# Earlier loads around a gated recurrence, its stores on ScalarE's queue, and its decayed queries all on VectorE

## The chip, the cores and the metric

The program runs on one core of a Trainium2 chip. Its engines are TensorE (PE in the profile), VectorE (DVE), ScalarE (ACT), GpSimd (POOL) and SyncE (SP); each has its own instruction stream and they synchronise by semaphores. DMAs are issued by SP, ScalarE or POOL, and sixteen DMA engines move the bytes. The metric is the device time of one execution in microseconds, lower is better; the median of three runs stands for a kernel.

## The reference

One layer of a hybrid decoder on two groups of requests, a prompt of 1024 tokens and eight sequences of four new tokens, 1056 tokens in all. Cut to what the change touches:

```python
z = einsum('btd,de->bte', rmsnorm(x, norm1), w_in)      # one input projection
q, k_c, k_s, k_w, g_nsa, hq, hf, hi, hg, m_a, m_b = split(z)
o_a = gated sum of compressed, selected and window attention
# the gated recurrence (HGRN2), 4 heads, 128 keys x 128 values:
q = silu(hq) * 128 ** -0.5
f = lb + (1 - lb) * sigmoid(hf)
o, s_new = gla_scan(q, 1 - f, v=hi, log(f), s0)
o_b = rmsnorm(o, gnorm) * silu(hg)
x = x + (sigmoid(m_a) * (o_a @ w_proj_a) + sigmoid(m_b) * (o_b @ w_proj_b)) @ w_out
x = x + mixture_of_experts(rmsnorm(x, norm2))
```

`gla_scan` walks over the tokens in chunks. With `cum` the running sum of log f in a chunk, the output is `sum_s q_t k_s exp(cum_t - cum_s) v_s` over the earlier tokens of the chunk plus `q_t exp(cum_t)` times the state; the state is then multiplied by `exp(last)` and gets `k_s exp(last - cum_s) v_s` added.

## The kernel before

The program is a list of nine stages (`build`, line 3371). Each stage holds one program for each engine. A stage ends when all five engines have arrived (`emit`, line 172); after that VectorE first clears the semaphores of the stage before, one by one, while the other engines go on at once. Semaphores made with `own_sem` are not cleared and may be used across stages. All buffers are cut from one arena in SBUF. Six of the stages matter here, in this order.

**Projections** (`projections_stage`, line 838). Its third part, `columns_rotary` (line 494), multiplies 24 chunks of 128 output columns, two to a round, twelve rounds. For each chunk VectorE splits the weights into a high and a low half (lines 615, 617), one chunk ahead, TensorE does 72 products of 352 columns (lines 252 to 254) into three of six banks, and ScalarE copies the banks out (line 760) and stores them in `zT` (line 764). In the first nine rounds VectorE also rotates one tile of 128 tokens (`rotary`, line 619), which TensorE transposes at the end of the round and early in the next (lines 722 to 729), and ScalarE keeps and stores the results (lines 769 to 781).

Beside it, from the fourth round on, runs the preparation of the recurrence: eight items m, each one head and half of the prompt (512 tokens). All items use the same buffers: `fs`, `hq`, `key`, `cum`, and one `block`, which `recurrence_row` cuts into `ek`, `qh`, `qe`, `kl`, `near`, `R` and `last`. `sq` is another name of `cum`. Item m goes like this:

- POOL stores the block of item m-1 (line 548) once VectorE's factors of m-1 are done (`prep_done`), and then loads `fs` and `hq` of item m (lines 542, 543).
- ScalarE takes the sigmoids of both (lines 787, 788), then evicts the first third of its round, and takes the logarithm (line 797).
- VectorE's `differences` (line 645) builds `key`, multiplies `hq` by its sigmoid (line 654), scans the logarithms (line 656), and fills the block with differences of the sums. It does so after the round's second weight split, and before the round's rotary.
- ScalarE takes exponentials in place (lines 804 to 812).
- VectorE's `factors` (line 675) multiplies by keys and queries. It comes in the next round, between the two weight splits. Its last product (line 684) raises `prep_done`.

At its end POOL also multiplies the output gates by their sigmoid (`gate_rows`, line 558) in two halves: load (line 556), ScalarE's sigmoid (line 792, ahead of a round's evictions), product (line 560), store (line 562). Both halves use one buffer.

**Compression of the prompt** (`prompt_compress_stage`, line 1019). SP loads six parameter tensors (line 893) and four pieces of rows (line 1028); TensorE begins with line 900, once all six parameters are there. POOL has no program in it.

**Attention of the prompt** (`prompt_stage`, line 1105). POOL begins by clearing a buffer, numbering the cache's pages and issuing two indirect loads of 1 MB each for the next stage (`Ahead`, lines 1059 to 1102).

**Sample** (`sample_stage`, line 1546). Eight sequences of the second group, one after the other. The products of a sequence's hidden layer (`hidden`, line 1707) raise `x_used`; the part of a sequence that follows them runs beside the hidden layer of the next, and for the last sequence alone. SP stores each sequence's three branch results by six small DMAs (line 1644).

**Recurrence of the prompt** (`hgrn_prompt_stage`, line 2212). Eight tiles of 128 tokens. SP issues the loads of all tiles at the stage's start: the block rows (line 2230, 1458 KB) and values with gates (line 2231, 512 KB) of each, with a triangle between (line 2233). Then it stores the output of each tile (line 2236), and at last the state (line 2238). For each tile:

- the *decayed queries* (line 2246), one product of 128 x 384 for each head: heads 0 and 1 on VectorE, 2 and 3 on POOL;
- TensorE's `inside` (lines 2295, 2301): the part inside the tile, and the transposition of the keys (line 2308), copied by ScalarE (line 2262);
- VectorE's triangle mask (line 2352);
- TensorE's `outputs` (lines 2319, 2320) and the state's sum (line 2325);
- VectorE's state update, four instructions of line 2365;
- ScalarE's squares and root (lines 2268, 2272), VectorE's reciprocal (line 2369) and the four scaled outputs (line 2375). These go into one of two buffers, so line 2375 of tile i first waits for the store of tile i-2.

VectorE's order for tile i is: queries of tile i+2, state update of i, reciprocal and outputs of i, mask of i+2.

**Merge** (line 2384) reads the recurrence's outputs back and follows; two stages for the experts and the final sum come after it.

## Time and profile before

| | before |
|---|---|
| median of the runs shown | 2485.44 us |
| runs shown | 2481.20, 2485.44, 2491.33 us |
| the profiled execution, its own time | 2492.3 us |
| its span, first to last instruction | 2490.3 us |
| busy in it: PE, VectorE, ScalarE, POOL | 87%, 54%, 41%, 12% |
| mean granted clock of TensorE | 0.925 |

A granted clock of 1.00 is TensorE at 2.4 GHz, 0.50 is 1.2 GHz. All times in the rows below are from this one execution, in microseconds from its first instruction. Matmuls overlap, so the time from one start to the next is what one costs. Where a row of the timeline ends in brackets, these give the idle time of the engine just before, and what ended it. "SPq" and "ACTq" are the queues of SP and ScalarE issuing a DMA. A row of a stretch has its window and length, then the busy time (x instructions) of PE, PEld (the loading of weights into TensorE), VectorE, ScalarE, POOL, then the granted clock, the mean busy share of the DMA engines and the GB/s that they moved.

### The profile page before, as it was taken

What the parts mean: (1) busy time and instruction counts of PE and PEld (TensorE: products, weight loads), DVE (VectorE), ACT (ScalarE), POOL (GpSimd) and SP (SyncE); (2) the same over time, 40 slices, a digit from 0 to 9 for tenths busy, and PEclk for the clock granted to TensorE, in tenths of its full rate; (3) what the DMA queues carried; (4) which work ended last, traced back from release to release, by engine and by line L of the source; (5) the groups of instructions that cost most, each with busy time, mean ns of one, the idle gap of its engine ahead of it and who ended that gap; (6) DMA issues with size and microseconds to landing.
All of it is one profiled execution on the core that took longest, in us unless ns stands there. A gap on an engine that the chain in (4) does not pass through costs nothing.

```text
span 2490.3 us, 33247 instructions
## 1 busy us (share of the span) xinstructions
PE 2168.5 (87%) x12487; PEld 1664.1 (67%) x12487; DVE 1337.7 (54%) x2091; ACT 1010.5 (41%) x1323; POOL 296.0 (12%) x273
## 2 busy tenths in 40 slices
PE   7999999895999998999996589899249999999980
PEld 6899999895444445777774555455138888888860
DVE  4220246641566645555553424133449999999965
ACT  3111134441223233444441321034147878787842
POOL 0000000020122211111101110000111111111102
PEclk9999999996799999999996889899569999999995
DMA  4232345573400006445433653322079999999947
GB/s 165 100 143 65 116 153 195 194 259 93 189 13 5 9 5 254 179 169 230 167 131 125 227 161 91 138 101 101 19 303 416 410 415 411 418 413 415 411 163 312
DMA packets 114604, 490.67 MB, mean 197 GB/s; under 512 B 21568, under 2 KB 54256, under 8 KB 93544
## 3 DMA queue, kind: packets, MB, share of 16 engines
q1 hardware_dynamic: 71992, 329.17, 34.2%
q0 software_dynamic: 19408, 113.95, 11.9%
q10 hardware_dynamic: 23104, 46.20, 4.9%
q8 instruction: 65, 1.06, 0.2%
q14 instruction: 35, 0.29, 0.0%
HBM read 403.07 MB, written 93.09 MB: 199 GB/s over the span
## 4 chain that ended last, share of the span: by engine, by line
PE 62%; DMA 6%; DVE 6%; issue 2%; ACT 2%; POOL 1%; SPq 1%; ACTq 0%; DVEq 0%; POOLq 0%; PEldq 0%
PE ps L252 10%; PE ps L254 10%; PE ps L253 10%; PE ps L2701 5%; PE ps L2626 4%; PE ps L1343 3%; PE ps L1704 2%; PE ps L1325 2%; PE ps L1757 1%; PE ps L3120 1%; DMA arena<-scratch_zT 1%; PE ps L1355 1%; PE ps L1368 1%; DMA scratch_ob<-arena 1%; PE ps L1299 1%
## 5 line engine op out<-in xcount | busy, mean ns | idle before, releaser
L3252 DVE TENSOR_TENSOR e_low<-e_raw,e_high 128x2048 fp32r<-128x2048 f32 x192 | 430.4, 2283 | 55.7 <-ACT e_high L3190 55.7
L3190 ACT ACTIVATE e_high<-e_raw 128x2048 fp32r<-128x2048 f32 x192 | 356.8, 1912 | 18.9 <-ACT arena L3209 18.9
L252 PE MATMUL ps<-e_high,e_x_high 128*128 128x512 f32 x512 | 203.3, 397 | 10.1 <-DVE e_low L3252 7.5
L254 PE MATMUL ps<-e_high,e_x_low 128*128 128x512 f32 x512 | 200.9, 392 | 0.0
L253 PE MATMUL ps<-e_low,e_x_high 128*128 128x512 f32 x512 | 200.5, 392 | 0.0
L252 PE MATMUL ps<-h_high,wc_high 128*128 128x352 f32 x576 | 189.1, 328 | 10.3 <-DVE wc_low L617 9.0
L253 PE MATMUL ps<-h_low,wc_high 128*128 128x352 f32 x576 | 186.9, 324 | 0.0
L254 PE MATMUL ps<-h_high,wc_low 128*128 128x352 f32 x576 | 186.8, 324 | 0.0
L1407 ACT ACTIVATE arena<-ps 128x1024 f32<-128x1024 f32 x74 | 75.4, 1024 | 215.2 <-PE ps L1328 110.4
L252 PE MATMUL ps<-w_high,h_high 128*128 128x326 f32 (+1 forms) x432 | 149.1, 345 | 10.0 <-DVE w_low L351 5.0
L254 PE MATMUL ps<-w_high,h_low 128*128 128x326 f32 (+1 forms) x432 | 147.8, 342 | 0.0
L253 PE MATMUL ps<-w_low,h_high 128*128 128x326 f32 (+1 forms) x432 | 147.5, 341 | 0.0
L1999 DVE TENSOR_TENSOR s_x_low<-ps,s_x_high 128x512 fp32r<-128x512 f32 x128 | 88.1, 689 | 93.9 <-ACT s_x_high L1909 90.9
L2626 PE MATMUL ps<-arena 128*128 128x352 f32 x384 | 123.5, 483 | 9.1 <-DVE arena L2821 7.7
L2701 PE MATMUL ps<-arena 128*128 128x512 f32 x288 | 128.6, 601 | 3.1 <-POOL arena L2514 3.1
L252 PEld LDWEIGHTS ps<-e_high,e_x_high 128*128 128x128 f32 x512 | 97.3, 190 | 29.9 <-issue 10.7
L252 PEld LDWEIGHTS ps<-h_high,wc_high 128*128 128x128 f32 x576 | 109.3, 190 | 11.8 <-issue 8.3
L2626 PEld LDWEIGHTS ps<-arena 128*128 128x128 f32 x384 | 76.2, 201 | 55.2 <-issue 9.0
L252 PE MATMUL ps<-s_x_high,s_w_high 128*128 128x512 f32 (+1 forms) x256 | 111.6, 436 | 1.6 <-DVE s_x_low L1999 1.6
L1909 ACT ACTIVATE s_x_high<-ps 128x512 fp32r<-128x512 f32 x128 | 76.1, 596 | 88.2 <-PE ps L1704 88.2
L252 PE MATMUL ps<-e_high,e_hid_high 128*128 128x512 f32 x256 | 103.5, 404 | 8.3 <-DVE e_hid_low L3273 8.3
L254 PEld LDWEIGHTS ps<-e_high,e_x_low 128*128 128x128 f32 x512 | 96.7, 189 | 20.3
(535 smaller groups left out, 4391.7 us busy)
## 6 DMA issues: line engine op xcount, KB each, us to landing
e_raw<-in_w_gate SPq DMA_DIRECT2D x32, 2048.0 KB, 10.1
e_raw<-in_w_up SPq DMA_DIRECT2D x32, 2048.0 KB, 9.5
e_raw<-in_w_down SPq DMA_DIRECT2D x32, 2048.0 KB, 10.5
scratch_yb<-arena ACTq DMA_DIRECT2D x32, 512.0 KB, 11.1
scratch_zT<-arena ACTq DMA_DIRECT2D x24, 528.0 KB, 2.6
wc_raw<-in_w_cols SPq DMA_DIRECT2D x24, 512.0 KB, 5.8
scratch_hp<-arena POOLq DMA_DIRECT2D x8, 1458.0 KB, 6.8
arena<-scratch_hp SPq DMA_DIRECT2D x8, 1458.0 KB, 19.0
```

Source lines behind the costliest of these rows:

```text
L252: nc.tensor.matmul(out, ah, bh, start=start, stop=False)
L253: nc.tensor.matmul(out, ah, bl, start=False, stop=False)
L254: return nc.tensor.matmul(out, al, bh, start=False, stop=stop)
L1325: nc.tensor.matmul(out, key[a][r, b * P:(b + 1) * P], qr[q][r, i % 2], start=(m == 0), stop=False)
L1343: ins = nc.tensor.matmul(ps[c, out_bank(i, br)], v[:, c], prob[:, s % NP, kv], start=(s == first_of[group]), stop=(s == last_of[group]))
L1407: nc.scalar.activation(prob[:, s % NP].rearrange("p a n -> p (a n)"), ps[:, bank:bank + 2].rearrange("p a n -> p (a n)"), ACT.Exp, scale=A ...
L1909: nc.scalar.activation(xh[:, j % NX], ps[:, bank("x", j)], ACT.Copy).then_inc(x_high, 1)
L1999: nc.vector.tensor_tensor(xl[:, j % NX], ps[:, bank("x", j)], xh[:, j % NX].bitcast(F32), ALU.subtract).then_inc(x_low, 1)
L2626: ins = nc.tensor.matmul(ps[:, 2 * (n % 2) + s, 0:W3], w[:, s, c, b * P:(b + 1) * P], oT[:, s, c, g * W3:(g + 1) * W3], start=(c == 0), st ...
L2701: ins = nc.tensor.matmul(ps[:, 4 + 2 * u + half], mg[:, u, c], wo[:, c, half * 512:(half + 1) * 512], start=(c == 0), stop=(c == KD - 1))
L3190: nc.scalar.activation(high[m][:, c], raw[m][u][:, c], ACT.Copy).then_inc(high_ready[m], 1)
L3252: nc.vector.tensor_tensor(low[m][u][:, c], raw[m][u][:, c], high[m][:, c].bitcast(F32), ALU.subtract).then_inc(split_ready[m], 1)
```

## The change

It has four parts.

1. *Preparation.* POOL's loads of item m+1 are issued ahead of the store of item m, once VectorE's differences of item m are taken (`diffs_ready`, before: after the factors of the previous item and behind the store). The query product writes into the block's `qe` instead of `hq`, so VectorE's wait for the block's store moves ahead of it, and `qe` is then the factor of `qh` and is scaled in place. ScalarE's sigmoid of `hq`, which writes `cum`, waits for the factors of the item before. The block stores are all issued in the loop, so the first gate product now comes after the last block's store; the first load of gates comes one item earlier.
2. *Compression and attention.* POOL's numbering of the pages and the two indirect loads move from the start of the attention stage to the compression stage, with a wait for their landing.
3. *End of the sample stage.* The tiles' places become the first eight of the arena, with semaphores of their own (class `Tiles`). SP issues the loads of six tiles once the last hidden-layer product is done, ahead of the last sequence's stores. SP's loads in the recurrence stage shrink to the triangle and two tiles.
4. *Recurrence.* All four heads' decayed queries are on VectorE and POOL has no program. The store of tile i-1 is issued by ScalarE behind the root of tile i.

```diff
+class Tiles:
+    AHEAD = 6
+    def __init__(self, k, d):
+        size = HH * HROW + 2 * HH * P
+        places = [k.arena[:, i * size:(i + 1) * size] for i in range(QT)]
...
+        self.loaded = [k.own_sem(f"hp_loaded{i}") for i in range(QT)]
+    def load(self, sp, i):
+        sp.dma_start(self.rows[i].rearrange("p h n -> p (h n)"), self.d["hp"][i]).then_inc(self.loaded[i], 16)
+        sp.dma_start(self.vg[i].rearrange("p a n -> p (a n)"), self.d["zh"][tile(i), :]).then_inc(self.loaded[i], 16)
...
 def columns_rotary(k, d, res, hT, wbuf, wsplit, ident, rows_out, before):
...
-            pool.wait_ge(prep_done, m)
+            pool.wait_ge(diffs_ready, m)
             pool.dma_start(fs, d["zT"][HH + h, :, cols]).then_inc(prep_loaded, 16)
             pool.dma_start(hq, d["zT"][h, :, cols]).then_inc(prep_loaded, 16)
...
+        load(0)
         for m in range(PREP):
-            if m:
-                store(m - 1)
-            load(m)
-            if m == PREP - 2:
+            if m + 1 < PREP:
+                load(m + 1)
+            store(m)
+            if m == PREP - 3:
                 pool.wait_ge(transposed, 2 * NT)
                 pool.wait_ge(kv_stored, 32 * NT + 32)
                 load_gates(0)
         gate_rows(0)
         load_gates(1)
-        store(PREP - 1)
         gate_rows(1)
...
             dve.wait_ge(q_sigmoid, m + 1)
-            step(nc.vector.scalar_tensor_tensor(out=hq, in0=sq, scalar=DK ** -0.5, in1=hq, op0=ALU.mult, op1=ALU.mult))
+            dve.wait_ge(prep_stored, 16 * m)
+            step(nc.vector.scalar_tensor_tensor(out=own["qe"], in0=tiled(sq), scalar=DK ** -0.5, in1=tiled(hq), op0=ALU.mult,
+                                                op1=ALU.mult))
             dve.wait_ge(log_ready, m + 1)
             step(nc.vector.tensor_tensor_scan(cum, reset, fs, 0.0, ALU.mult, ALU.add))
-            dve.wait_ge(prep_stored, 16 * m)
...
-            nc.vector.tensor_tensor(own["qh"], own["qh"], tiled(hq), ALU.mult)
-            nc.vector.tensor_tensor(own["qe"], tiled(hq), tiled(cum), ALU.mult)
+            step(nc.vector.tensor_tensor(own["qh"], own["qh"], own["qe"], ALU.mult))
+            nc.vector.tensor_tensor(own["qe"], own["qe"], tiled(cum), ALU.mult)
...
             nc.scalar.activation(fs, fs, ACT.Sigmoid).then_inc(f_sigmoid, 1)
+            act.wait_ge(prep_done, m)
             nc.scalar.activation(sq, hq, ACT.Sigmoid).then_inc(q_sigmoid, 1)
...
 def prompt_compress_stage(k, d, res, ident, c0, ahead):
...
+    def gpsimd(pool):
+        ahead.number_rows(k.nc, pool, d)
+        ahead.rows(k.nc, d, ahead.xc, 0, 0)
+        pool.wait_ge(ahead.xc_loaded[0], 32)
...
 def prompt_stage(k, d, res, stash, ident, ahead):
...
-        ahead.number_rows(nc, pool, d)
-        ahead.rows(nc, d, ahead.xc, 0, 0)
...
 def sample_stage(k, d, stash, ident, c0, ahead, tiles):
...
+            if b == NSEQ - 1:
+                sp.wait_ge(x_used, NSEQ * PIECES)
+                for i in range(Tiles.AHEAD):
+                    tiles.load(sp, i)
             sp.wait_ge(out_ready, b + 1)
...
 def hgrn_prompt_stage(k, d, ident, tiles):
...
-        for i in range(QT):
-            sp.dma_start(flat(rows[i]), d["hp"][i]).then_inc(loaded[i], 16)
-            sp.dma_start(flat(vg[i]), d["zh"][tile(i), :]).then_inc(loaded[i], 16)
-            if i == 0:
-                sp.dma_start(tri, d["tri"]).then_inc(tri_loaded, 16)
-        for i in range(QT):
-            sp.wait_ge(o_ready, i + 1)
-            sp.dma_start(d["ob"][tile(i), :], flat(o[:, i % 2])).then_inc(stored[i % 2], 16)
+        sp.dma_start(tri, d["tri"]).then_inc(tri_loaded, 16)
+        for i in range(Tiles.AHEAD, QT):
+            tiles.load(sp, i)
...
-    def gpsimd(pool):
-        for i in range(QT):
-            pool.wait_ge(loaded[i], 32)
-            if i >= 2:
-                pool.wait_ge(att_ready, i - 1)
-            for h in range(2, HH):
-                decayed(nc.gpsimd, i, h).then_inc(qR_pool, 1)
...
+        def store(i):
+            act.wait_ge(o_ready, i + 1)
+            act.dma_start(d["ob"][tile(i), :], flat(o[:, i % 2])).then_inc(stored[i % 2], 16)
...
             root(i)
+            if i:
+                store(i - 1)
             if i + 2 < QT:
                 turned_keys(i + 2)
+        store(QT - 1)
...
-            for h in range(2):
-                decayed(nc.vector, i, h).then_inc(qR_dve, 1)
+            for h in range(HH):
+                decayed(nc.vector, i, h).then_inc(qR_ready, 1)
```

## Rows read from the trace of the kernel before

**Rows 1.** Stretches of the projection, one or two rounds each: busy us, clock, DMA

```profile
361.70:386.10 24.40, 24.40 (x157) 24.36 (x156) 14.40 (x33) 12.50 (x24) 0.23 (x1) 1.00 0.57 198
...
411.06:438.19 27.13, 24.81 (x154) 24.27 (x155) 16.39 (x37) 13.44 (x27) 1.82 (x3) 1.00 0.59 205
...
491.99:543.01 51.02, 47.79 (x290) 47.48 (x291) 25.83 (x44) 21.28 (x36) 9.92 (x10) 0.97 0.69 244
543.01:568.50 25.49, 24.93 (x144) 24.64 (x144) 5.50 (x10) 8.33 (x16) 6.86 (x4) 0.94 0.57 204
```

**Rows 2.** Timeline of TensorE at the last round's start: start us, us, what

```profile
543.01 0.66 PE L252 MATMUL ps<-h_high,wc_high 128*128 128x352 f32 x1 [3.23 <-DVE wc_low L617]
```

**Rows 3.** Timeline of POOL: a block's store, which the next item's loads follow

```profile
441.97 0.76 POOL L548 DMA_DIRECT2D scratch_hp<-arena  x1 [25.31 <-DVE arena L684]
```

**Rows 4.** Timeline of ScalarE: the sigmoid of the item loaded after that store

```profile
450.07 0.63 ACT L787 ACTIVATE arena<-arena 128x512 f32<-128x512 f32 x1 [11.04 <-DMA arena<-scratch_zT]
```

**Rows 5.** Timeline of VectorE: the scan of the same item

```profile
455.00 1.23 DVE L656 TENSOR_TENSOR_SCAN arena<-arena 128x512 f32<-128x512 f32 x1 [3.04 <-ACT arena L797]
```

**Rows 6.** DMA issues of the page: count, KB each, us from issue to landing

```profile
scratch_hp<-arena POOLq DMA_DIRECT2D x8, 1458.0 KB, 6.8
arena<-scratch_hp SPq DMA_DIRECT2D x8, 1458.0 KB, 19.0
...
scratch_zh<-arena POOLq DMA_DIRECT2D x2, 1024.0 KB, 5.3
```

**Rows 7.** Timeline of POOL at the projection's end: gates, and the last block's store

```profile
533.09 4.62 POOL L560 TENSOR_TENSOR arena<-arena 128x2048 f32<-128x2048 f32 x1 [10.24 <-ACT arena L792]
...
547.98 0.76 POOL L548 DMA_DIRECT2D scratch_hp<-arena  x1 [4.28 <-DVE arena L684]
...
556.26 0.80 POOL L562 DMA_DIRECT2D scratch_zh<-arena  x1 [0.30 <-POOL arena L560]
```

**Rows 8.** Chain of waits over the span: start us, us, what

```profile
568.47 2.64 DMA scratch_zT<-arena
...
573.94 7.11 DMA arena<-in_cmp_b2v
...
1347.73 1.69 DMA scratch_branches<-arena
...
1373.72 19.67 DMA scratch_ob<-arena
...
1418.13 2.43 DMA out_hgrn_p<-arena
```

**Rows 9.** Timeline of TensorE: the sample stage's last hidden-layer product

```profile
1319.82 0.40 PE L254 MATMUL ps<-s_x_high,s_w_low 128*128 128x510 f32 x1
```

**Rows 10.** Stretch of the recurrence stage in which its tiles are loaded

```profile
1357.20:1369.00 11.80, 9.38 (x197) 8.75 (x198) 5.89 (x8) 1.19 (x2) 5.85 (x6) 0.51 1.01 423
```

**Rows 11.** Timeline of VectorE in the recurrence stage

```profile
1355.49 0.48 DVE L2337 MEMSET arena<- 128x512 f32 x1
1357.34 1.66 DVE L2246 TENSOR_TENSOR arena<-arena 128x384 f32<-128x384 f32 x2 [1.37 <-DMA arena<-scratch_zh]
1362.10 1.66 DVE L2246 TENSOR_TENSOR arena<-arena 128x384 f32<-128x384 f32 x2 [3.10 <-DMA arena<-scratch_zh]
...
1370.47 1.12 DVE L2365 SCALAR_TENSOR_TENSOR arena<-arena,ps 128x128 f32<-128x128 f32 x4 [1.08 <-PE ps L2325]
...
1373.61 0.68 DVE L2352 TENSOR_TENSOR arena<-ps,arena 128x512 f32<-128x512 f32 x1
1374.21 1.02 DVE L2246 TENSOR_TENSOR arena<-arena 128x384 f32<-128x384 f32 x2
...
1377.42 0.68 DVE L2352 TENSOR_TENSOR arena<-ps,arena 128x512 f32<-128x512 f32 x1
...
1393.48 1.13 DVE L2375 SCALAR_TENSOR_TENSOR arena<-ps,arena 128x128 f32<-128x128 f32 x4 [12.64 <-DMA scratch_ob<-arena]
...
1415.37 1.12 DVE L2365 SCALAR_TENSOR_TENSOR arena<-arena,ps 128x128 f32<-128x128 f32 x4 [1.81 <-PE ps L2325]
```

More of the change, by code:

```diff
@@ L1016, in biases, with prompt_compress_stage @@
         step.close()
-def prompt_compress_stage(k, d, res, ident, c0):
+def prompt_compress_stage(k, d, res, ident, c0, ahead):
     n = SEQ // CSTR
@@ L1543, in prompt_stage, with sample_stage @@
     k.stage(sync=sync, tensor=tensor, scalar=scalar, vector=vector, gpsimd=gpsimd)
-def sample_stage(k, d, stash, ident, c0, ahead):
+def sample_stage(k, d, stash, ident, c0, ahead, tiles):
     nc, ps = k.nc, k.ps
@@ L2209, in vector, with hgrn_prompt_stage @@
         dve.wait_ge(self.diff, 2)
-def hgrn_prompt_stage(k, d, ident):
+def hgrn_prompt_stage(k, d, ident, tiles):
     nc, ps = k.nc, k.ps
-    rows = [k.buf(HH, HROW) for _ in range(QT)]
-    own = [recurrence_row(row) for row in rows]
-    vg = [k.buf(2, HH * P) for _ in range(QT)]
+    k.low = tiles.words
+    vg, loaded = tiles.vg, tiles.loaded
+    own = [recurrence_row(row) for row in tiles.rows]
     qR, klT, att, o = k.buf(2, HH, (HG - 1) * P), k.buf(2, HH * P), k.buf(2, HH, P), k.buf(2, HH, P)
@@ L2219, in hgrn_prompt_stage @@
     sem = lambda what: k.sem(f"hp_{what}")
-    loaded = [sem(f"loaded{i}") for i in range(QT)]
-    tri_loaded, state_out, qR_dve, qR_pool = sem("tri_loaded"), sem("state_stored"), sem("qR_dve"), sem("qR_pool")
+    tri_loaded, state_out, qR_ready = sem("tri_loaded"), sem("state_stored"), sem("qR_ready")
     att_ready, att_masked, kl_turned, klT_ready = sem("att_ready"), sem("att_masked"), sem("kl_turned"), sem("klT_ready")
@@ L2379, in vector @@
                 masked(i + 2)
-    k.stage(sync=sync, tensor=tensor, scalar=scalar, vector=vector, gpsimd=gpsimd)
+    k.stage(sync=sync, tensor=tensor, scalar=scalar, vector=vector)
 def merge_stage(k, d, ident, route):
@@ L3388, in build @@
         attention = k.high
-        ahead = Ahead(k, attention)
+        ahead, tiles = Ahead(k, attention), Tiles(k, d)
         k.high = top
```

16 lines of the change are left out of this document (8 added, 8 removed).

## The prediction

> **What bounds the kernel now.** I read the stretches of the trace first, then the engines' own rows inside the two stretches that the change touches, then the chain of waits. Four groups of edits touch four stages, so each is costed in its own stage.
>
> The projection stage is bound by TensorE as long as nobody holds it up. The table of stretches [rows 1] shows one round of the column projection (two weight chunks) that runs without a gap: 24.40 us, all of it busy, granted clock 1.00 (2.4 GHz). From the seventh round on it has gaps: three rounds take 26.9 to 27.1 us (the first stands there: 27.13 us with 24.81 us busy), the next two together 51.02 us with 47.79 busy, and the last 25.49 us. The mean clock of the last two stretches is 0.97 and 0.94, so part of them ran at 1.2 GHz, behind a gap. The gap ahead of the last round, 3.23 us, was ended by VectorE's split of the weights [rows 2], so VectorE is late there.
>
> Why is it late? In each of these rounds VectorE also prepares one half head of the recurrence, and that forms a ring. POOL stores the finished block (441.97 us, [rows 3]), and only then issues the loads of the next half head. ScalarE idles 11.04 us for them and starts its sigmoid at 450.07 [rows 4], and VectorE gets to its scan at 455.00 [rows 5], 13.0 us after the store was issued. The ring takes the 26.9 to 27.1 us of these rounds, longer than TensorE's 24.4, and once the buffered weights are used up TensorE goes at the ring's pace.
>
> The recurrence stage follows the sample stage, whose last store lands at 1347.73 + 1.69 = 1349.42 [rows 8], and ends at 1418.13 + 2.43 = 1420.56, so it takes 71.1 us. VectorE waits 12.64 us there before line 2375, until 1393.48 [rows 11], for a 256 KB store that SP issued at 1373.72 and that took 19.67 us [rows 8]: SP's queue still held the loads of the eight tiles, and they ran at 423 GB/s [rows 10].
>
> **The change part by part.**
>
> *Preparation: loads ahead of the store, gate by `diffs_ready`.* The loads of a half head are issued when the previous half head's differences are taken, a full weight split, a rotary and the factors earlier. ScalarE then finds its data at once. What is late next is the block's store: `block` is single, and the wait for it moves ahead of the query product, which now writes into the block. The store lands 6.8 us after its issue [rows 6], so at 441.97 + 6.8 = 448.8. The product takes about 0.7 (the duration of a 128x512 product in [rows 11]), so the scan could start at 449.5 instead of 455.0. ScalarE's logarithm still waits for that round's first eviction and must not be later; TensorE delivers it 3.9 us into a round, which leaves room. The ring shrinks by 5.5 us to about 21.4 us, below TensorE's 24.4, and TensorE is the bound again. The new wait of ScalarE for `prep_done` queues the evictions behind it, but a ring with 3 us to spare has the factors done before the round begins.
>
> The gain is what the rounds are over TensorE's own time. Three rounds: about 2.6 us each over 24.4, 7.8 in all. A round without rotary is 24.93 busy at mean clock 0.94, so 23.4 at full clock [rows 1]. The two rounds of 51.02 then need 47.1 with a few transposes (3.9 gained), and the last one gives 1.5. Sum: 13.2 us. The low end counts the idle time alone, 3 x 2.3 + 3.23 = 10.2, as if the slow clock stayed. The high end is 15, if the rounds without rotary come down to 22.9.
>
> *The gate rows behind the last store.* POOL now does the first gate multiplication after the last block's store. From that multiplication to the second gate store it took 556.26 - 533.09 = 23.2 us [rows 7], with the last block's store inside a landing that it waited for anyway. With 1.1 us ahead of it, and 5.3 us for the gates' store to land [rows 6], the chain needs 29.6 us after the last factors. The eleventh round begins at 491.99 - 7.8 + 23.7 = 507.9. Its scan should come some 7 us into it, and before, the next block store followed a scan by 13.9 us (441.97 + 26.9 - 455.00), with a rotary that this round doesn't have; so the last factors are done between 525 and 529. I take 527, and the chain ends near 556.6. TensorE's end with its last eviction and store (568.47 + 2.64 = 571.1 before, [rows 8]) comes at 557.9. So I cost it at nothing; the cover is 1.3 us, and what goes beyond that is lost one for one. ScalarE's evictions behind the second gate sigmoid have two chunks of free banks.
>
> *The first indirect loads in the compression stage.* POOL idles in that stage, and in the attention stage nothing waited for these two loads, so there they free nothing. In the new place 2 MB flow beside the parameters. The last of these lands at 573.94 + 7.11 = 581.05 [rows 8], and TensorE starts only then. POOL needs about 6 us for the page numbers, so the gather starts near 577 and overlaps the landing by 4 us at most. Bounds 0 and 2.6 us; I take 1, because most parameter bytes are in by then.
> The Trainium skill, "DMA: Bandwidth & Descriptors", section on queues, rings and completion order, says that each DMA engine takes turns between the queues for which it has work. By that rule the tail of the parameters runs at half speed beside the gather: the sum would be 1.6 us longer than mine. No row of this trace has the two side by side.
>
> *Six tiles loaded at the end of the sample stage.* SP issues them after the last hidden-layer product, at about 1320.2 [rows 9], while nothing else moves. 6 x (1458 + 512) KB are 12.1 MB; at 423 GB/s, with 2 us to the first byte, they are in at 1351. The last branch stores, issued from the same queue up to 1347.73, land behind them as the store of 1373.72 did, near 1352.7 instead of 1349.4: 3.3 us lost (0 if they overtake, 6 if the loads are slower). They are issued long before VectorE's last result, so SP's issue time is covered. Two tiles (4 MB, 10 us) are left for the recurrence stage and are wanted only in its second half.
>
> *The recurrence itself.* At the stage's start VectorE first clears the semaphores of the stage before and sets two buffers; that lasts until 1355.97 [rows 11]. Before, the loads hid that; now the first query follows at once, 6.6 us after the stage's start. From the first query to the first state update 1370.47 - 1357.34 = 13.1 us went by, 3.10 of them waiting for the second tile's loads: 10.0 remain. VectorE's pace per tile without a wait was 1377.42 - 1373.61 = 3.81 us with two heads' queries. Two more heads cost 0.93 with POOL silent (1.02 for a pair that overlaps its neighbour, [rows 11]), so 4.74; 1.66 for a pair is the price beside POOL, which is gone, and stays as the high bound (1.3 us more a tile, 9 us in all). Seven periods are 33.2 us. From the last update to the end it was 1420.56 - 1415.37 = 5.2 us, and the last store from ScalarE's queue costs the same. Together 6.6 + 10.0 + 33.2 + 5.2 = 55.0 against 71.1: 16.1 gained, and 12.8 after the 3.3 above. The store wait of 12.64 is gone because no load is left in any queue by the time the first output is stored, some 19 us into the stage. ScalarE's issue of a store stands between a root and a copy of keys that isn't ready yet, so it is covered.
>
> *Sum.* -13.2 + 1.0 - 12.8 = -25.0 us. The profiled execution took 2492.3 us (span 2490.3 and 2.0 around it), 6.9 above the median of the runs shown, 2485.44. I put the difference on the median: 2460.4, so 2460 us.
>
> **The rivals.**
> 1. *The preparation keeps its pace*, because the store's landing or the logarithm takes the place of the load's landing. For it: `block` is single, and the ring now runs through its store. Against: 3 us to spare. Then the last factors stay at about 547.7 (the store that follows them is at 547.98, [rows 7]), the gate chain ends 29.6 us later at 577.3, 6.2 after the old end: 2485.4 + 6.2 + 1.0 - 12.8 = 2479.8 us.
> 2. *The recurrence gives nothing back.* Its queries on VectorE cost the high bound, 9 us, and the stage starts 6 us late instead of 3.3: about 1 us left. 2485.4 - 13.2 + 1.0 - 1.1 = 2472 us. A variant: the stores from ScalarE's queue still wait, at most the old 12.6 us. The Trainium skill, same page, section "Issuing engines are not separate DMA queues", speaks for it: transfers run on the same sixteen engines whoever issues them, so another queue saves only issue time. The trace has nothing on it, since ScalarE issued no store beside these loads; in my sum the loads are through by then.
> 3. *Slower than before.* The block's store takes as long as the recurrence's tile loads do when many are queued, 19.0 us [rows 6]. Seven rings then take 14.6 us and the landing each (10 in the two rounds without rotary), and the last factors, with the gate chain behind, set the end. The kernel is slower from a landing of some 13.4 us on; at 19.0 it takes about 2524 us. Against: it was 6.8 with both loads queued right behind it, and the DMA share of these rounds is 0.59, not the 1.01 of the recurrence's loads [rows 1, 10].
>
> **How the numbers follow.** Forecast 0.76, rival 1 0.08, rival 2 0.12, rival 3 0.04. The range: 15 and 16.1 us gained with nothing lost give 2454, and 5 us for the scatter of the runs shown 2449; the low ends (10.2 gained in the preparation, 2.6 lost in the compression, 6 at the stage's start, and the high query price) give 2477. That takes in rival 2 and leaves out rivals 1 and 3. A measurement of this kernel tells about 0.5% (12.4 us, 2473 us) from no change. Faster by more: the forecast, and rival 2 for two thirds, 0.84. Within it: 0.12. Slower: 0.04.
>
> **What would show it.** In the changed profile: rounds 7 to 9 of the projection at 24.4 us with no idle of TensorE and clock 1.00; ScalarE's wait for the loads gone and a short wait of VectorE for the block's store in its place; the stage's end near 558, with the gate store close to it. TensorE's first product of the compression within 11 us of its stage's start. In the recurrence: a start some 3 us later after the last branch store's issue than before, no wait for `scratch_ob`, state updates 4.7 to 4.9 us apart, and 55 us from start to end. The prediction is wrong if the gate chain ends the projection late, if the branch stores land much more than 4 us late, or if the state updates are 6 us apart.

## The result and the profile after

| | before | after |
|---|---|---|
| median of five runs | 2487.36 us | 2466.21 us |
| lowest to highest | 2481.20 to 2493.03 | 2464.09 to 2468.01 |
| the profiled execution, its own time | 2492.3 us | 2466.2 us |
| its span | 2490.3 us | 2464.4 us |
| mean granted clock of TensorE | 0.925 | 0.928 |

The ratio is 0.9914, with a 95% interval of 0.9894 to 0.9934: 21 us faster, clear of the scatter. The forecast was 2460 us, with a range of 2449 to 2477. With the experiments the changed kernel was run once more, at 2461.63 us, ratio 0.9902 (0.9880 to 0.9924).

What the document learns from is less the total than where it came from. The two profiled spans differ by 25.9 us. Cut where each stage ends, as the chain of waits gives it (by a landing; the compression by VectorE's last instruction), they split as follows, in us.

| stage | before | after | difference | forecast |
|---|---|---|---|---|
| projections | 571.1 | 556.3 | -14.8 | -13.2 |
| compression | 42.0 | 45.1 | +3.1 | +1.0 |
| attention | 332.4 | 332.5 | +0.1 | 0 |
| sample | 403.9 | 406.4 | +2.6 | +3.3 |
| recurrence | 71.1 | 52.2 | -18.9 | -16.1 |
| merge and dispatch | 394.0 | 394.0 | 0 | 0 |
| experts | 613.5 | 615.5 | +2.0 | 0 |
| combine | 62.2 | 62.3 | +0.1 | 0 |

First the projection. Stretches of three full rounds of the changed kernel, one of 24 us over the next, and the rest up to the last product (window and length; busy us of PE, PEld, VectorE, ScalarE, POOL; clock, DMA share, GB/s):

```profile
406.00:430.30 24.30, 24.30 (x156) 24.26 (x155) 16.40 (x36) 12.85 (x24) 1.83 (x3) 1.00 0.58 210
430.30:454.70 24.40, 24.40 (x156) 24.36 (x155) 16.71 (x38) 12.85 (x24) 1.83 (x3) 1.00 0.56 210
454.70:479.00 24.30, 24.30 (x156) 24.26 (x155) 16.45 (x37) 12.84 (x24) 1.83 (x3) 1.00 0.59 217
491.00:515.00 24.00, 24.00 (x151) 24.00 (x151) 12.52 (x24) 13.71 (x23) 2.78 (x4) 1.00 0.75 256
515.00:553.60 38.60, 38.13 (x240) 37.84 (x238) 11.49 (x19) 11.90 (x22) 12.35 (x6) 1.00 0.55 209
```

Where [rows 1] had 26.9 to 27.1 us with idle time in them, TensorE is now busy all of a 24.3 to 24.4 us round, and the clock stays at 1.00 to the end (0.97 and 0.94 in the last rows of [rows 1]). What VectorE waits for from 340 to 560 us, the three largest waits (us in total, times, longest):

```profile
DVE arena L676 <- ACT arena L817: 28.7, 8, 3.8
DVE wc_high L633 <- PE ps L254: 22.7, 10, 5.4
DVE arena L670 <- ACT arena L806: 12.6, 8, 1.9
```

The split of the weights (L633) waits for TensorE and no longer the other way round. Loads and the block's store don't appear in the whole list; the scan's wait (L676) is for the logarithm, which comes behind a round's first evictions. Then the chain at the stage's end, and the last branch stores and the recurrence's end further on:

```profile
553.66 2.64 DMA scratch_zT<-arena
...
559.29 7.24 DMA arena<-in_cmp_b2v
...
1333.15 7.22 DMA scratch_branches<-arena
...
1390.61 1.99 DMA scratch_ob<-arena
```

These answer to [rows 8]. The stage still ends with TensorE's last eviction (556.30), and the wait for the block store of the recurrence is gone: the chain's next DMA after the branch stores is the very last output. The price is the 7.22 us in which the branch stores land, where it was 1.69. VectorE in the recurrence stage:

```profile
1346.85 3.77 DVE L2267 TENSOR_TENSOR arena<-arena 128x384 f32<-128x384 f32 x8
...
1355.24 1.12 DVE L2382 SCALAR_TENSOR_TENSOR arena<-arena,ps 128x128 f32<-128x128 f32 x4 [0.65 <-PE ps L2342]
...
1365.60 1.11 DVE L2382 SCALAR_TENSOR_TENSOR arena<-arena,ps 128x128 f32<-128x128 f32 x4
...
1368.48 1.96 DVE L2267 TENSOR_TENSOR arena<-arena 128x384 f32<-128x384 f32 x4
1370.35 1.12 DVE L2382 SCALAR_TENSOR_TENSOR arena<-arena,ps 128x128 f32<-128x128 f32 x4
...
1388.21 1.12 DVE L2382 SCALAR_TENSOR_TENSOR arena<-arena,ps 128x128 f32<-128x128 f32 x4 [1.81 <-PE ps L2342]
```

The 12.64 us of [rows 11] are gone, four heads' queries take 1.96 us, and the state updates come 4.75 us apart (1365.60 to 1370.35).

### The profile page after: what moved, and what is told of

Read it like the earlier page. It is cut to its first block, busy times and chain, and to the rows that moved or that the text cites. A ratio compares the mean times of both kernels' runs of the same rounds, so it can differ in the third digit from the quotient of the medians.

```text
span 2464.4 us, 33232 instructions
## 1 busy us (share of the span) xinstructions
PE 2162.6 (88%) x12487; PEld 1660.0 (67%) x12487; DVE 1342.0 (54%) x2107; ACT 1013.2 (41%) x1323; POOL 278.6 (11%) x257
## 4 chain that ended last, share of the span: by engine, by line
PE 84%; DVE 5%; DMA 5%; issue 2%; ACT 1%; POOL 1%; SPq 1%; DVEq 0%; ACTq 0%; POOLq 0%; PEldq 0%
PE ps L252 16%; PE ps L254 16%; PE ps L253 16%; PE ps L2718 5%; PE ps L2643 4%; PE ps L1366 3%; PE ps L1731 3%; PE ps L1348 2%; PE ps L1784 1%; PE ps L3137 1%; PE ps L1378 1%; PE ps L1391 1%; PE ps L1322 1%; PE ps L1354 1%; PE ps L1771 1%
## 5 line engine op out<-in xcount | busy, mean ns | idle before, releaser
L3207 ACT ACTIVATE e_high<-e_raw 128x2048 fp32r<-128x2048 f32 x192 | 356.8, 1912 | 18.9 <-ACT arena L3226 18.9
L253 PEld LDWEIGHTS ps<-e_low,e_x_high 128*128 128x128 f32 x512 | 97.2, 190 | 19.4
```

Source lines behind the costliest of these rows:

```text
L253: nc.tensor.matmul(out, ah, bl, start=False, stop=False)
L3207: nc.scalar.activation(high[m][:, c], raw[m][u][:, c], ACT.Copy).then_inc(high_ready[m], 1)
```

## The experiments

My theory was the forecast's: the preparation's gain is a shorter ring with TensorE as the bound again, the recurrence's gain is the missing wait for its stores, and the price is the branch stores behind the early loads. Open were the compression's 3.1 us, what each of the recurrence's edits is worth, and whether the stores' queue or the early loads took the wait away. All kernels were run in three groups, the first four rows of the table, the next four and the last four; the kernel before, beside each, had medians of 2488.4, 2487.5 and 2488.5 us.

| kernel | median | lowest to highest | ratio to before, 95% |
|---|---|---|---|
| the changed kernel again | 2461.63 | 2456.56 to 2468.76 | 0.9902 (0.9880 to 0.9924) |
| preparation undone | 2476.09 | 2469.53 to 2482.86 | 0.9953 (0.9938 to 0.9969) |
| first gather undone | 2460.12 | 2456.01 to 2464.86 | 0.9892 (0.9869 to 0.9914) |
| four tiles ahead | 2454.71 | 2453.88 to 2455.81 | 0.9867 (0.9844 to 0.9890) |
| loads after the factors | 2464.04 | 2458.95 to 2471.56 | 0.9912 (0.9897 to 0.9927) |
| two heads' queries on POOL | 2462.24 | 2453.37 to 2464.30 | 0.9887 (0.9870 to 0.9904) |
| no tile ahead | 2466.85 | 2463.44 to 2467.65 | 0.9912 (0.9900 to 0.9925) |
| stores from SP | 2466.56 | 2458.01 to 2468.23 | 0.9906 (0.9891 to 0.9921) |
| four ahead, queries on POOL | 2456.79 | 2450.84 to 2465.16 | 0.9881 (0.9864 to 0.9899) |
| four ahead again | 2460.57 | 2459.24 to 2464.56 | 0.9894 (0.9878 to 0.9909) |
| branch stores from ScalarE | 2464.52 | 2459.09 to 2468.45 | 0.9898 (0.9882 to 0.9914) |
| no tile ahead, stores from SP | 2478.95 | 2471.04 to 2484.28 | 0.9961 (0.9946 to 0.9977) |

The medians of one and the same kernel differ by 5 or 6 us between groups, so for effects of a few microseconds I read the lengths of stages in the profiled executions, and the medians only where the effect is larger.

**The changed kernel again.** No edit.

> The changed kernel once more, beside the variants. Its profiled execution took 2466.2 us and its five times lie within 4 us. Theory: the stages keep their lengths of that trace (projection end at 556.3, compression 45.1, sample 406.4, recurrence 52.2 us), 2464 to 2468. Rival: the compression's 45.1 us and the end of the sample stage, where the trace shows TensorE at 1.2 GHz in different places than before, change from execution to execution, and single stages move by 3 us.

The rival held. The compression stage took 42.9 us this time; the projection ended at 555.0 and the attention took 327.6 instead of 332.5 us, of which the last section has the reason. The compression stage in both executions, the first one above:

```profile
556.30:601.44 45.14, 30.37 (x168) 29.09 (x168) 5.90 (x22) 2.61 (x10) 4.19 (x9) 0.60 0.46 121
```

```profile
555.01:597.88 42.87, 27.57 (x168) 26.34 (x168) 5.90 (x22) 2.62 (x10) 4.20 (x9) 0.64 0.49 127
```

The same 168 products take 30.37 or 27.57 us of TensorE, at a mean clock of 0.60 or 0.64, with every other engine alike. So the difference is TensorE's: it came up from 1.2 GHz later in the first (between 585 and 590 its clock is 0.58 there and 0.93 in the second). The experts' +2.0 us are no cost of the change either: in the second execution they took 613.4 us, as before.

**The preparation undone.** Edit: `columns_rotary` as it was.

```diff
...
-        load(0)
         for m in range(PREP):
-            if m + 1 < PREP:
-                load(m + 1)
-            store(m)
-            if m == PREP - 3:
+            if m:
+                store(m - 1)
+            load(m)
+            if m == PREP - 2:
...
```

> The changed kernel with the preparation as it was before (loads behind the store, product into hq). Theory: the preparation's gain is a matter of that stage alone, so the projection ends at 571 again instead of 556.3, the rest stays: 2466 + 14.8 = 2481 us. Rival: part of the 14.8 us was the clock of that execution; then only the idle time of TensorE comes back, some 10 us, and the time is 2476.

2476.09 us, 14.5 above the changed kernel beside it; the projection ended at 569.72 instead of 555.01, 14.7 later. ScalarE and TensorE in the stage:

```profile
ACT arena L805 <- DMA arena<-scratch_zT: 65.7, 7, 11.4
```

```profile
PE ps L252 <- DVE wc_low L635: 9.1, 5, 3.4
```

The loads' wait is back (65.7 us in seven rounds), and behind it TensorE's 9.1 us of idle for the split. From 330 us to the last product, in this kernel and in the changed one beside it (rows as above):

```profile
330.00:567.00 237.00, 226.23 (x1405) 223.89 (x1403) 127.38 (x266) 107.08 (x200) 26.96 (x30) 0.99 0.57 200
```

```profile
330.00:552.30 222.30, 221.85 (x1402) 221.26 (x1400) 127.13 (x266) 109.69 (x200) 26.34 (x29) 1.00 0.59 213
```

TensorE is idle for 10.8 us against 0.5, and the same products take it 226.2 us against 221.9; the clock is 0.94 between 440 and 467 and 0.93 between 527 and 551, where it was 1.00. So 10.3 of the 14.7 us are idle time, and 4.4 are the same products taking longer, for the most part by the clock. The theory's 14.8 held and the rival's 10 fell; the rival's 2476 us was met only because the changed kernel beside it took 2461.6 and not 2466.

**Loads after the factors.** Edit in POOL's `load(m)`:

```diff
-            pool.wait_ge(diffs_ready, m)
+            pool.wait_ge(prep_done, m)
```

> The changed kernel, with one wait altered: a half head's loads still go ahead of the store, but only when the factors of the half head before are done, not already its differences. Theory: what matters is how early the loads are issued. From the factors' end on the ring is again load (about 6 us to land), sigmoid, 5 us to the scan, 14 us to the factors: 25.5 to 26.1 us against TensorE's 24.4 us a round, so five or six rounds lose 1 to 1.7 us each and the projection ends 5 to 9 us later: 2467 to 2471 us where the changed kernel takes 2462. Rival: taking the loads out from behind the store was the whole gain and the earlier point adds nothing: 2462 us and rounds of 24.4.

Both missed. The projection ended 2 to 3 us later (558.5 against 556.3 and 555.0), the median was 2.4 us above that of the changed kernel in the group before, which by itself says nothing, and TensorE had no gap at all. VectorE's waits and the end of the stage's chain:

```profile
DVE arena L673 <- DMA scratch_hp<-arena: 25.0, 7, 5.9
```

```profile
533.98 4.62 DMA scratch_zh<-arena
538.90 5.31 DMA arena<-scratch_zh
544.23 1.92 ACT arena L812
546.23 4.63 POOL arena L578
551.15 4.70 DMA scratch_zh<-arena
...
555.93 2.53 POOLq L187
```

Now VectorE does wait for the block's store, 25.0 us in seven rounds, as the forecast had thought for the change itself. The stores of neighbouring blocks are 24.3 to 25.4 us apart, so the ring is a little over TensorE's 24.4 and the buffered weights bear it. What is late is the gate chain: its last store lands at 555.85, and POOL's drain, the instruction that closes its part of the stage (line 187), takes 2.53 us more, so the stage ends at 558.5. ScalarE had come to its own end behind TensorE's last products at 557.1, so the gate chain costs 1.4 us here. Where TensorE itself is done moves from execution to execution: with the preparation as changed the projection ended between 555.0 and 556.8 in the others. So of the 14.7 us at least 11 come from taking the loads out from behind the store, and 1.4 to 3.5 from issuing them at the differences, the surer part of it by way of the gate chain, which then stays just inside TensorE's time.

**The first gather undone.** Edit:

```diff
-    def gpsimd(pool):
-        ahead.number_rows(k.nc, pool, d)
-        ahead.rows(k.nc, d, ahead.xc, 0, 0)
-        pool.wait_ge(ahead.xc_loaded[0], 32)
...
+        ahead.number_rows(nc, pool, d)
+        ahead.rows(nc, d, ahead.xc, 0, 0)
```

> The changed kernel with the first two indirect loads back in the attention stage. Theory 1: the gather beside the parameters is what made the compression stage 3.1 us longer; without it 42.0 us, and 2463 us. Theory 2: the parameters landed as before (7.24 against 7.11 us), and the 3 us come from where TensorE's clock rises in that stage, which this edit leaves alone: the stage stays near 45 us, first product 10.0 instead of 10.3 us after its start, and the time 2466 us.

The compression stage took 42.86 us without the gather, and 42.87 with it in the execution beside it. So the gather costs nothing; the stage's extra 3 us were the clock, as theory 2 has it, only that theory 2 expected the clock to be late here too. The last parameter landed after 7.92 us without the gather and after 7.24 and 7.75 with it.

**Four tiles ahead, twice.** Edit:

```diff
-    AHEAD = 6
+    AHEAD = 4
```

> Four tiles instead of six are loaded at the end of the sample stage. Theory: the last branch stores took 7.22 us to land because they queue behind the loads; 8 MB are through by 1328, before the first of these stores is issued at 1329.7, so they land in 1.7 us and the recurrence starts 5.5 us earlier: 2461 us. The four tiles left take 19 us from its start and the first output's store comes at the end of that, so it still finds the queues empty. Rival: the loads in the recurrence stage hold up a query or the first outputs' stores again, and the 5.5 us are given back or more: 2466 to 2472 us, with a wait of VectorE for loads or for scratch_ob in the trace.

> Four tiles ahead once more, beside the kernel with POOL's share. Theory: 2454 to 2457 us again, sample stage 402.5 us with the last branch store landing in 1.7. Rival: its lead over the changed kernel (2454.7 against 2461.6) was the clock of those executions, of which TensorE's mean granted clock would tell: then single executions near 2462 to 2466 show up here as they did for the changed kernel.

```profile
1328.43 1.68 DMA scratch_branches<-arena
```

In both the branch stores landed in 1.68 us, the sample stage took 402.5 and 402.3 us (406.4 and 406.7 with six), and the recurrence 53.2 (52.2 and 52.8 with six), without a wait for loads or stores. The two stages together took 455.8 and 455.6, with six 458.7 and 459.5 (and 459.1 to 460.4 in three other kernels with the same code in these two stages). That is 2.9 to 3.9 us, less than the 5.5 expected: with six the landing was 5.45 in the second execution, not 7.22, and the recurrence itself is 0.5 to 1 us longer with four. The time was 2454.7 in one group and 2460.6 in the other, so part of the first lead was chance, as that rival says.

**The queries of two heads on POOL.** Edit:

```diff
+    def gpsimd(pool):
+        for i in range(QT):
+            pool.wait_ge(loaded[i], 32)
+            if i >= 2:
+                pool.wait_ge(att_ready, i - 1)
+            for h in range(2, HH):
+                decayed(nc.gpsimd, i, h).then_inc(qR_pool, 1)
...
-            for h in range(HH):
+            for h in range(2):
                 decayed(nc.vector, i, h).then_inc(qR_ready, 1)
```

> The changed kernel with the decayed queries of two heads back on POOL. Theory: VectorE works without a gap at 4.75 us a tile in the changed kernel, TensorE's own work is near 4.5, so VectorE loses two heads (about 0.95 us a tile) but the pace can only fall to TensorE's: the recurrence stage gets 1 to 2 us shorter, 2460 us. Rival: POOL's pair takes 2.0 to 2.3 us and slows VectorE's pair to 1.66 as in the trace of before, so the query comes later and the stage is 3 to 9 us longer: 2465 to 2471 us.

The recurrence stage took 51.2 us, 1.6 less than the 52.8 of the second execution (52.2 to 53.6 in the five with that code), and the updates came 4.53 us apart. A stretch in the middle of the stage, first with POOL, then of the changed kernel:

```profile
1352.00:1376.00 24.00, 24.00 (x593) 23.18 (x591) 20.01 (x62) 10.90 (x56) 4.88 (x6) 1.00 0.16 58
```

```profile
1358.00:1382.00 24.00, 23.97 (x580) 22.06 (x579) 23.82 (x72) 10.18 (x50) 0.00 (x0) 1.00 0.16 58
```

With POOL's share TensorE is full and VectorE has 4 of 24 us free; without it VectorE is full, and TensorE does 580 products in the time of 593. So the queries on VectorE are no gain: they cost 0.22 us a tile, 1.5 in the seven periods. A difference of 1.6 us doesn't show in the medians (2462.2).

**No tile ahead, with the stores on either queue.** Edits: the first sets `AHEAD = 0`, the second has the stores from SP as well.

```diff
-    AHEAD = 6
+    AHEAD = 0
```

```diff
+        for i in range(QT):
+            sp.wait_ge(o_ready, i + 1)
+            sp.dma_start(d["ob"][tile(i), :], flat(o[:, i % 2])).then_inc(stored[i % 2], 16)
...
-            if i:
-                store(i - 1)
```

> The changed kernel, but all eight tiles are loaded in the recurrence stage, as before; the outputs' stores stay on ScalarE's queue. It shows what that queue is worth by itself. Theory 1: a store on a queue of its own is served beside the loads and lands in some 3 to 6 us, VectorE doesn't wait for it, and the stage goes at the pace of the loads: some 40 us for these and two tiles more, 53 to 57 us, while the sample stage gets its 4 us back: 2460 to 2463 us. Theory 2: transfers of all queues share the engines, the store still lands behind the loads, VectorE waits some 12 us for it as before, and the time is 2470 to 2475 us.

> All eight tiles loaded in the recurrence stage and the outputs stored by SP, as before; all queries on VectorE. With ScalarE's queue for the stores the stage took 61.8 us. Theory: SP's first store lands behind the loads again, VectorE waits 10 to 13 us for it, and the stage takes 70 to 73 us: 2475 us, so the queue alone is worth about 10 us as long as the loads are in the stage, and the queries on VectorE nothing. Rival: without POOL beside it VectorE is so much quicker that the stage is near 62 us with either queue: 2466 us.

The recurrence took 61.8 us with ScalarE's queue and 70.9 with SP's, where the kernel before had 71.1; the medians, from two groups, are 12 us apart. VectorE's waits for a store, ScalarE's queue first:

```profile
DVE arena L2392 <- DMA scratch_ob<-arena: 2.7, 3, 1.3
```

```profile
DVE arena L2388 <- DMA scratch_ob<-arena: 11.6, 1, 11.6
```

The chain of the second has that store:

```profile
1352.20 20.08 DMA scratch_ob<-arena
```

From SP the first store lands 20.1 us after its issue, as in [rows 8]. From ScalarE it was issued at 1353.62 and VectorE's wait for it ended at 1361.65, so it landed in 8.0 us while the same loads were running. Neither theory for the first kernel had it whole: the queue of its own takes most of the wait away, 2.7 us in three waits instead of 11.6, but the stage was longer than theory 1 had it, 61.8 against 53 to 57, for the updates in its middle were 5.6 to 6.0 us apart, and VectorE also waited 6.4 us for the loads of the first three tiles:

```profile
DVE arena L2267 <- DMA arena<-scratch_zh: 6.4, 3, 2.8
```

This the six tiles ahead take away too. Of the second kernel the theory held.

**Stores from SP, with six tiles ahead.** Edit as in the second one above, with `AHEAD = 6`.

> The changed kernel with six tiles ahead, but the outputs' stores issued by SP as before. Theory: the last two tiles are in before the first output is stored, no queue holds a load then, and it makes no difference who issues: 2462 us, no wait of VectorE for scratch_ob. Rival: the queue matters by itself (SP's waits stand in line, or ScalarE's issue helps): over 2 us of difference in the recurrence stage.

The recurrence took 53.5 us, with no wait for a store, inside the 52.2 to 53.6 of the five executions with the stores on ScalarE's queue. What differs is the end: from the last update it takes 5.2 us instead of 4.4, since SP issues the state behind the last output. So the theory held: with the loads ahead the queue is worth 0.8 us at the stage's end and nothing else that these traces show. The median, 2466.6, says nothing about this: two of its runs are at 2458 and 2460 with a mean clock of 0.931 and 0.930, and three at 2467 to 2468 with 0.926 and 0.927.

**The last branch stores from ScalarE.** Edit:

```diff
-            sp.wait_ge(out_ready, b + 1)
-            for br in range(3):
...
+            if b < NSEQ - 1:
+                branch_rows(sp, b)
...
+        branch_rows(act, NSEQ - 1)
```

> The changed kernel (six tiles ahead), with the last sequence's six branch stores issued by ScalarE instead of SP, behind whose loads they landed 4.2 to 7.2 us after the last issue. Theory: a queue of its own is served beside the loads, as the outputs' stores were with all tiles in the recurrence stage, but at its share of engines that are full, so small stores land within 2 to 4 us of the last issue and the sample stage is 2 to 4 us shorter: 2459 us. Rival: they wait for the same engines as before whoever issues, 5 to 7 us to land: 2462 to 2466 us.

```profile
1336.26 4.75 DMA scratch_branches<-arena
```

The last of them still took 4.75 us, between the two expectations and inside the 4.2 to 7.2 of the other traces with six ahead. The sample stage took 406.2 us (406.4 to 407.5 from SP), and the median is 2464.5, so a queue of its own brought nothing here and the rival held in the time. The loads moved 441 GB/s up to 1338 and were through by about 1340, and the store landed at 1341.0; in the changed kernel they were through by about 1339 and SP's store landed at 1340.4. From either queue it was in about 1 us behind the loads. Why it didn't pass them, as the outputs' store does with all tiles in the recurrence stage, stays open.

**Four ahead and the queries on POOL.** Both edits.

> Four tiles ahead and the decayed queries of two heads on POOL. With six ahead, POOL's share made the recurrence stage 1.6 us shorter (51.2 against 52.8 us); with four ahead alone the time was 2454.7. Theory: the two add up, 2453 us, state updates 4.5 us apart once the loads are in. Rival: POOL's queries collide with the four loads that now run in the stage's first 19 us, and the stage is no shorter than ahead4's 53.2 us: 2455 us.

The recurrence took 52.3 us and the sample stage 401.8: 454.1 together, 1.5 less than with four ahead alone and 5.4 less than the changed kernel's 406.7 + 52.8 = 459.5. Of the 1.6 us the recurrence gave 1.0 (53.2 to 52.3); the other 0.5 is in the sample stage, which has the same code in both, so that the two add up is shown in part only. The rival's 53.2 fell. The median beside four ahead alone is 2456.8 against 2460.6. Updates were 4.53 us apart. By stages it is the best version; by medians it lies ahead of the changed kernel (0.9881 against 0.9902 and 0.9914), but the intervals overlap.

## Why the prediction was right

**The preparation** (forecast -13.2, measured -14.8, and 14.7 by undoing it). The mechanism, a ring brought below TensorE's round, is shown. The term that was too small is that of the rounds without rotary: I had them at 23.4 us, and they came down to 23.0 (six evictions 3.84 us apart, 549.33 to 553.17), near the 22.9 of the high end, 15. By the forecast's own 23.4 the last round gives 25.49 - 23.4 = 2.1 us and not 1.5, so its sum should have read 13.8. The step that failed is what is late next. I named the block's store; in the changed kernel it is ScalarE's logarithm behind the first evictions (28.7 and 27.8 us of VectorE's waits in the two executions), and the store is waited for not at all in the first and for 1.0 us in the second. Only where the loads are issued later does that wait grow, to 25.0 us.

**The gate chain** (0, and it was 0). I put its end 1.3 us ahead of TensorE's. The second gates' store was issued at 548.92:

```profile
548.92 0.79 POOL L580 DMA_DIRECT2D scratch_zh<-arena  x1 [0.30 <-POOL arena L578]
```

It had landed by 553.6, when POOL's drain began (count, min/median/max in ns, first and last start):

```profile
L187 POOLq DRAIN  x1: 2520/2520/2520, 553.6 to 553.6; - x1
```

So POOL was done at 556.1 and ScalarE, the last engine, at 556.4: the cover is 0.2 to 0.3 us, and in the second execution it is no more (554.9 and 555.1). The step that failed is the end of this chain: I had left the drain out, and with it my 556.6 would have been 559.1, behind TensorE's 557.9. That the cost was nothing all the same is luck: the last factors were done at 525.5 instead of 527, and from there to the landing it was 28.1 us instead of 29.6. What goes beyond so thin a cover is lost, as the run with the later loads showed: there this chain is the end.

**The compression** (+1, bounds 0 to 2.6, measured 0). The step that failed is the overlap: I had POOL ready within 6 us.

```profile
564.98 0.20 POOL L1117 CAST arena<-arena 128x16 f32<-128x16 int32 x1 [6.89 <-DMA arena<-in_lane]
...
566.59 1.06 POOL L1108 DMA_INDIRECT arena<-in_cache_cmp,arena  x1 [0.28 <-POOL arena L1126]
```

From the stage's start it took 9.6 us (556.99 to 566.59): POOL waits 6.89 us for a small table that is in the same crowd as the parameters, and issues the gather at 566.59, when the last parameter (559.29 + 7.24 = 566.53) has landed. They never ran side by side, so the rule of the Trainium skill ("DMA: Bandwidth & Descriptors", section on queues, rings and completion order) that I had weighed there, engines taking turns between queues, wasn't tried at this place. It bears on the store beside the loads with no tile ahead: 8.0 us instead of 20.1 agrees with turns.

**The end of the sample stage** (+3.3, bounds 0 to 6). 406.2 to 407.5 us in the eight executions with six tiles ahead, 401.8 to 402.5 in the five with four or none: +4.5. The mechanism held. The single profile of before hid some of it (403.9), for TensorE did part of that stage's tail at 1.2 GHz there: 78 products took 6.4 us of it between 1336 and 1344.6, and 3.6 at full clock in the changed kernel.

**The recurrence** (-16.1, measured -18.9). Its four terms were 6.6, 10.0, 33.2 and 5.2; measured were 6.5 (1340.37 to 1346.85), 8.4 (to 1355.24), 33.0 (to 1388.21) and 4.4 (to 1392.60). The term that was off is the second: I took it from before with only the wait for loads taken out, but there TensorE was mostly at 1.2 GHz [rows 10]: 217 products took it 10.9 us at a mean clock of 0.56, and 7.8 at 0.79 in the changed kernel. The fourth was 0.8 lower because the state no longer goes behind the last output. The price was right, 4.75 a tile against 4.74. What I had not seen is that 3.81 was never the pace of before. Without a wait for a load or a store its updates were 4.53 us apart, and VectorE waited for TensorE:

```profile
1402.12 1.12 DVE L2365 SCALAR_TENSOR_TENSOR arena<-arena,ps 128x128 f32<-128x128 f32 x4 [1.46 <-PE ps L2325]
...
1406.65 1.12 DVE L2365 SCALAR_TENSOR_TENSOR arena<-arena,ps 128x128 f32<-128x128 f32 x4 [0.64 <-PE ps L2325]
```

So moving the queries costs some 1.6 us in the stage, and the gain is that of the loads and stores alone.

**The rivals.** The preparation did not keep its pace, and the block's store landed in 5.7 us, not 19. Rival 2's variant, that a store from another queue waits all the same, had a rule of the Trainium skill for it ("DMA: Bandwidth & Descriptors", section "Issuing engines are not separate DMA queues"): another issuing engine saves only issue time. Measurement and page differ where the queue in front is deep (61.8 against 70.9 us), and agree where it is nearly drained (4.75 us for the branch stores, and 0.8 us at most for the outputs with six ahead). In the change as made no load was left when the first output was stored, and the variant had nothing to act on.

**The total.** The sum by stages, -25.0, met -25.9. That it came so close is in part luck: the preparation and the recurrence gave 4.4 us more than forecast, and the clock in the compression and the experts of that one execution took most of it back (+3.1 and +2.0). The median moved by 21.2 and 26.7 us in the two groups that had the changed kernel. I put the difference on 2485.4, a median of three, where larger groups have 2487 to 2488; the changed kernel's is 2462 to 2466.

What the two ways of getting rid of the store's wait bring, in single executions (the change: its second one, the first had 458.7), us:

| what is in the kernel | sample | recurrence | sum |
|---|---|---|---|
| no tile ahead, stores from SP | 402.0 | 70.9 | 472.9 |
| no tile ahead, stores from ScalarE | 402.4 | 61.8 | 464.2 |
| six ahead, stores from SP | 406.5 | 53.5 | 460.0 |
| six ahead, stores from ScalarE (the change) | 406.7 | 52.8 | 459.5 |
| four ahead, stores from ScalarE | 402.3 | 53.2 | 455.6 |
| four ahead, and two heads on POOL | 401.8 | 52.3 | 454.1 |

Read as a ladder, the two ways overlap: the queue alone brings 8.7 us, the early loads alone 12.9, and both 13.4. The 0.5 between the last two is no more than one and the same code scatters (458.7 to 460.4), so the early loads leave next to nothing for the queue to do; and two of the six tiles are a loss.

## What to carry to other kernels

Where a small store stands behind a deep queue of loads, either move it to a queue that has none or move the loads; here the early loads did nearly all of it, and the second is then worth only what is left. Load ahead only so much as is through before the next thing that somebody waits for is put in the same queue: of the two counts tried here that was four tiles, not six. A chain that is costed at nothing needs its cover counted to the very end, the closing drain of its engine included. And when an engine is relieved, look which one sets the pace beside it first: VectorE's 3.81 us a tile looked like the pace, and TensorE's 4.53 was.

## What the runs showed of the hardware

The time of one kernel goes with TensorE's mean granted clock, which each execution has of its own. Of 41 executions of the kernel before beside the experiments, the nine with a mean clock of 0.922 to 0.925 have a median of 2492.6 us, the 22 with 0.926 to 0.928 one of 2488.4, and the ten with 0.929 to 0.931 one of 2483.8. The profiles show where it happens: the compression stage, which TensorE enters at 1.2 GHz after the wait for the parameters, took 42.0 to 43.3 us in twelve executions but 45.1 and 46.5 in two (the changed kernel's first and four ahead's second execution). The attention stage took 332.4, 332.5 and 334.9 us in three (the kernel before, the changed kernel's first, and branch stores from ScalarE) and 327.6 to 329.1 in the other eleven. The same stretch of it in the changed kernel's first and second execution, from 22 us after the stage's start on:

```profile
623.44:643.44 20.00, 19.93 (x93) 11.36 (x91) 6.92 (x14) 3.32 (x4) 2.08 (x2) 0.58 0.54 210
```

```profile
619.88:639.88 20.00, 19.85 (x129) 10.51 (x127) 11.45 (x22) 5.59 (x7) 3.12 (x3) 0.92 0.56 214
```

TensorE is busy throughout in both, but stayed at 1.2 GHz longer in the first and got 93 instructions done where the second got 129; the rest of the stage then took 290.5 against 285.6 us, which is the whole difference. The other two slow ones are alike in this stretch (91 each, at 0.58 and 0.57).

The Trainium skill, "TensorE: Matmul & The Clock Gate", in its part 1 on the clock gate, says that how many products run slow before the clock rises differs from run to run of one kernel; the runs agree, and here it makes some 3 us in one stage, 5 in another and 9 in all. A stage that got a few microseconds longer in one profile is no sign of a cost until a second execution has it too.
